# A decoder block on eight cores: the last tile of rows squared, scaled and stored in quarters

**Trace summary.** The page is one execution under the profiler, slowest core; times in us unless marked ns, Lnnn a source line. Parts: engine busy times, 40 slices in busy tenths (PEclk is TensorE's granted clock), DMA queues, the critical chain, the costliest instruction groups (busy, mean ns, idle before and its releaser), DMA issues.

```text
span 1388.4 us, 28932 instructions; the slowest of 8 cores (1372.6 to 1388.4 us)
## 1 busy us (share of the span) xinstructions
PE 1276.2 (92%) x8854; PEld 686.9 (49%) x8854; DVE 618.9 (45%) x1603; ACT 599.4 (43%) x1104; POOL 228.2 (16%) x562
## 2 busy tenths in 40 slices
PE   2699999889899998888989998999989999999997
PEld 1345556445455555655545544554444444444443
DVE  1525543565545435663342254665553333343433
ACT  2646421356465566665656512445542222111111
POOL 0000000132212203431111001344440010000000
PEclk9899999999999999998999999999999999999998
DMA  7938073400020003002100123003012395444432
GB/s 161 245 99 220 13 143 63 104 15 20 13 47 13 13 7 68 13 9 44 29 1 2 31 46 71 12 4 62 2 42 81 62 145 137 173 151 153 152 122 91
DMA packets 37583, 99.96 MB, mean 72 GB/s; under 512 B 12480, under 2 KB 27200, under 8 KB 27584
## 3 DMA queue, kind: packets, MB, share of 16 engines
q0 software_dynamic: 10992, 36.93, 15.3%
q1 hardware_dynamic: 26448, 61.19, 13.3%
HBM read 118.26 MB, written 16.78 MB: 97 GB/s over the span
## 4 chain that ended last, share of the span: by engine, by line
PE 82%; DVE 6%; DMA 4%; ACT 4%; issue 4%; DVEq 0%; SPq 0%; ACTq 0%; POOL 0%; POOLq 0%
PE bk L852 28%; PE pvt L1037 16%; PE sc L852 16%; PE sc L912 6%; PE pvt L938 6%; PE sc L915 3%; PE bk L862 3%; DMA KV<-x 2%; ACT px L1141 2%; DMA R<-w_big 1%; PE pvt L982 1%; PE pvt L877 1%; PE pvt L834 1%; PE pvt L964 1%; DVE QYA L1288 1%
## 5 line engine op out<-in xcount | busy, mean ns | idle before, releaser
L852 PE MATMUL bk<-R,HT 128*128 128x512 bf16 (+1 forms) x1968 | 495.0, 371 | 8.2 <-DMA R<-w_big 5.6
L1141 ACT ACTIVATE px<-sc 128x512 bf16<-128x512 f32 (+4 forms) x576 | 279.0, 499 | 179.6 <-PE sc L915 81.6
L852 PEld LDWEIGHTS bk<-R,HT 128*128 128x128 bf16 x1968 | 183.7, 99 | 181.8 <-issue 38.1
L912 PE MATMUL sc<-QYA,KV 128*128 128x512 bf16 (+3 forms) x544 | 180.7, 334 | 18.3 <-ACT px L1141 17.1
L852 PE MATMUL sc<-R,HT 128*128 128x512 bf16 x848 | 195.2, 384 | 0.2 <-issue 0.2
L938 PE MATMUL pvt<-KV,px 128*128 128x129 bf16 x1648 | 183.9, 223 | 2.1 <-DVE U L1268 0.8
L938 PEld LDWEIGHTS pvt<-KV,px 128*128 128x128 bf16 x1648 | 130.7, 99 | 82.7 <-issue 10.5
L852 PEld LDWEIGHTS sc<-R,HT 128*128 128x128 bf16 x848 | 81.8, 99 | 91.0 <-issue 5.0
L808 POOL TENSOR_SCALAR_AFFINE_SELECT px<-px 128x128 bf16<-128x128 bf16 x256 | 76.3, 301 | 273.5 <-ACT px L1141 269.1
L1193 DVE TENSOR_TENSOR ta<-bk,rt 128x512 f32<-128x512 f32 (+2 forms) x80 | 44.6, 558 | 130.2 <-PE bk L852 122.6
L1037 PE MATMUL pvt<-HT,QYA 128*128 128x512 bf16 x384 | 90.7, 379 | 0.0
(11 more groups left out here) (157 smaller groups left out, 1449.0 us busy)
## 6 DMA issues: line engine op xcount, KB each, us to landing
R<-w_big POOLq DMA_DIRECT2D x20, 1024.0 KB, 11.7
KV<-x SPq DMA_DIRECT2D x19, 1024.0 KB, 7.8
R<-x SPq DMA_DIRECT2D x8, 1024.0 KB, 5.6
out<-KV SPq DMA_DIRECT2D x8, 1024.0 KB, 4.0
out<-R SPq DMA_DIRECT2D x8, 1024.0 KB, 4.0
rt<-ropeA SPq DMA_DIRECT2D x64, 96.0 KB, 3.2
HT<-w_out POOLq DMA_DIRECT2D x6, 1024.0 KB, 12.2
QYA<-x SPq DMA_DIRECT2D x5, 1024.0 KB, 7.0
```

The costliest lines, as they stand in the source:

```text
L852: i = e.matmul(p.BK[b.bank][:, 0:b.w], lhsT=p.HT[:, kc, b.tt * 128:(b.tt + 1) * 128], rhs=w_[:, kc, :], start=(kc == 0), stop=(kc == 15))
L912: i = e.matmul(bank[:, s.lo:s.hi], lhsT=p.KA[u.k][:, u.br - 1, s.kt * 128:(s.kt + 1) * 128], rhs=qs, start=True, stop=not biased, skip_gro ...
L1141: e.activation(out=p.PX[s.f % NPX][0:rows, s.lo:s.hi], in_=p.BK[s.f % 2][0:rows, s.lo:s.hi], func=ACTF.Exp, scale=1.0 / math.sqrt(128.0)). ...
```

**Timings so far.**

| what | us |
|---|---|
| median of 3 runs | 1389.68 |
| lowest and highest run | 1388.79, 1526.12 |
| the profiled execution, its time | 1389.44 |
| the profiled execution, span of its slowest core (core 1) | 1388.4 |
| spans of the eight cores | 1372.6 to 1388.4 |
| busy on that core: PE, DVE, ACT | 1276.2, 618.9, 599.4 |

**Computes.**

```python
def _rmsnorm(x, g):
    xf = x.astype(jnp.float32)
    y = xf * lax.rsqrt(jnp.mean(xf * xf, axis=-1, keepdims=True) + RMS_EPS)
    return (y * g.astype(jnp.float32)).astype(x.dtype)
...
        x = x + jnp.concatenate([y_a, y_b], axis=-1) @ w_out[l]
    return _rmsnorm(x, final_g)
```

**Change tried.** The last tile alone is treated in another way; the other 15 stay as they are. Each quarter of 512 columns is squared as soon as it is added, into a column of its own of a new 128x4 tile; VectorE sums the four columns; the scaling is four instructions of 512 columns, and each quarter is stored by a DMA of its own.

```diff
+    p.SSQ = sb("ssq", [128, 4], F32)
...
+    p.act_sq4, p.dve_s4 = sem("act_sq4"), sem("dve_s4")
...
 def sync_program(p):
-    for tt in range(NT - 3, NT):
+    for tt in range(NT - 3, NT - 1):
         e.wait_ge(p.dve_y, tt + 1)
         e.dma_start(out=ov[tt], in_=p.XO[tt % 4]).then_inc(p.d_out[tt % 4], 16)
     for i in range(4):
-        e.wait_ge(p.d_out[i], 16 * (NT // 4))
+        c = slice(512 * i, 512 * i + 512)
+        e.wait_ge(p.dve_y, NT + i)
+        e.dma_start(out=ov[NT - 1][:, c], in_=p.XO[(NT - 1) % 4][:, c]).then_inc(p.d_out[(NT - 1) % 4], 16)
+    for i in range(4):
+        e.wait_ge(p.d_out[i], 16 * (NT // 4 + (3 if i == (NT - 1) % 4 else 0)))
...
 def act_program(p):
     for tt in range(NT):
+        if tt == NT - 1:
+
+            for i, blk in enumerate((3, 0, 1, 2)):
+                c = slice(blk * 512, (blk + 1) * 512)
+                e.wait_ge(p.dve_add, 4 * tt + i + 1)
+                if i == 0:
+                    e.wait_ge(p.act_s2, 2 * tt)
+                e.activation(out=p.JUNK[:, c], in_=p.XO[tt % 4][:, c], func=ACTF.Square, accum_out=p.SSQ[:, i:i + 1]
+                             ).then_inc(p.act_sq4, 1)
+            e.wait_ge(p.dve_s4, 1)
+        else:
...
+        i = e.activation(out=p.SS2[:, tt:tt + 1], in_=p.SS2[:, tt:tt + 1], func=ACTF.Sqrt, scale=1.0 / D,
+                         bias=p.EPS_T[:, 0:1])
+        i.then_inc(p.act_s2, 1)
...
 def dve_program(p):
-        e.wait_ge(p.act_s2, 2 * tt + 2)
+        if tt == NT - 1:
+            e.wait_ge(p.act_sq4, 4)
+            e.tensor_reduce(out=p.SS2[:, tt:tt + 1], in_=p.SSQ[:], op=ALU.add, axis=mybir.AxisListType.X
+                            ).then_inc(p.dve_s4, 1)
+        e.wait_ge(p.act_s2, 2 * tt + (1 if tt == NT - 1 else 2))
         e.reciprocal(out=p.RS2[:, tt:tt + 1], in_=p.SS2[:, tt:tt + 1]).then_inc(p.dve_rs2, 1)
...
+        if tt == NT - 1:
+            for i in range(4):
+                c = slice(4 * i, 4 * i + 4)
+                e.scalar_tensor_tensor(out=xs3[:, c, :], in0=xs3[:, c, :], scalar=p.RS2[:, tt:tt + 1], in1=p.FG[:, c, :],
+                                       op0=ALU.mult, op1=ALU.mult).then_inc(p.dve_y, 1)
+            break
```

More of the change, by code:

```diff
@@ L1153, in act_program @@
     for tt in range(NT):
[L1154 to L1161, removed]
+        if tt == NT - 1:
[8 more added lines that the diff above has]
+        else:
+            e.wait_ge(p.dve_add, 4 * tt + 4)
+            if tt >= 1:
+                e.wait_ge(p.act_s2, 2 * tt)
+            e.activation(out=p.JUNK, in_=p.XO[tt % 4], func=ACTF.Square, accum_out=p.SS2[:, tt:tt + 1]
+                         ).then_inc(p.act_s2, 1)
+            e.wait_ge(p.act_s2, 2 * tt + 1)
+        i = e.activation(out=p.SS2[:, tt:tt + 1], in_=p.SS2[:, tt:tt + 1], func=ACTF.Sqrt, scale=1.0 / D,
+                         bias=p.EPS_T[:, 0:1])
+        i.then_inc(p.act_s2, 1)
 def dve_program(p):
```

**Effect.** New time over old: 0.9982, so close to no change.

| what | before | after |
|---|---|---|
| median, us (23 runs each) | 1389.43 | 1387.12 |
| ratio, with 95% interval | | 0.9982 (0.9975 to 0.9988) |
| the profiled execution, its time | 1389.44 | 1387.47 |
| span of its slowest core | 1388.4 (core 1) | 1386.1 (core 6) |

The ratio leaves disturbed executions out. It is 0.18% or 2.5 us, between 1.7 and 3.5 us: faster beyond the noise, and within 2%.

What follows compares the result with a forecast made beforehand. The prediction took the end of the kernel, behind the last matmul, as bound by one unhidden serial chain of 9.2 us. Its terms, -1.3 + 0.3 + 0.25 - 1.0, about -1.8 us, took 1389.7 to 1387.9 us, range 1386.0 to 1389.8.

Steps and rivals of the forecast that it cites:

- The tail is what bounds the end, and the rest stays: Behind the last matmul one serial chain of 9.2 us, 0.7% of the time, is all the change can touch.
- The square: 1.3 us go: Last tile's square and sum read, 2.01 us: three quarters move under matmuls, about 0.5 plus 0.2 us stay.
- The sum of the four columns and its hop: 0.3 us come: Added VectorE sum behind the last square, about 0.17 us, plus an engine hop of about 0.1 us.
- The scale in quarters: 0.25 us more: Last tile's scale of 2.35 us becomes four of about 0.65 us, adding 0.25 us up to the last quarter.
- The store under the scale: 1.0 us go: Last tile's store overlaps the scaling; the last quarter lands in about 3.0 us instead of 4.0.
- The sum: -1.8 us: All tail terms together: -1.3 + 0.3 + 0.25 - 1.0, about -1.8 us.
- The predicted time, 1387.9 us: Time of the whole changed kernel: 1389.7 - 1.8 us, with a range of 1386.0 to 1389.8 us.
- The way to the other side: Last quarter stores queue and take 5 us or more, scales cost 0.8 us each: no shorter tail, about 1390.5 us.

Runs made afterwards that it cites:

- the first comparison: The whole change against the kernel before, 23 runs each: 1389.43 to 1387.12 us, ratio 0.9982.
- a second: The whole change again, unedited, on the same chip, against the same runs of the kernel before as the one with three more squares: 1385.44 against 1387.44 us, ratio 0.9987.

**Why the prediction was right, and by which of its terms.**

The main cause of the outcome (1389.43 to 1387.12 us, ratio 0.9982) is the shorter serial chain behind the last matmul: from the start of the last add to the end of the core it fell from 9.86 to 7.97 us, and both halves of the change carry it. With the squares alone in quarters the chain was 8.79 us, with the scale and stores alone 8.86 us. These 1.9 us, on the cores that end last 1.9 to 2.1, are not the whole account: about 0.35 us come back outside the cores' spans, and the first comparison shows more than is left.

- **The tail is what bounds the end, and the rest stays.** Right for the chain, wrong by 0.35 us for the rest. The prediction held that the change acts only behind the last matmul. A kernel with three useless squares added there had a chain 6.00 us longer and took 5.7 us more (3.9 to 7.6), so a microsecond there is a microsecond of the time. The new tile and semaphores by themselves gave a ratio of 1.0000 (0.9991 to 1.0009). But the prediction put everything outside the chain at nothing, and the time was 1.00 to 1.12 us longer than the longest core span in 50 executions of the kernel before, 1.37 to 1.47 us in 34 of the changed one. The kernels with only the squares or only the scale and stores in quarters do not show this (1.00 to 1.13 us), the one with squares and scale in quarters and one store does (1.35 to 1.47 us). Why is open.
- **The square: 1.3 us go.** Right: 2.01 to 0.73 us. But the agreement is luck. The prediction took 0.5 us for the last quarter's square from a row of the profile that averages five shapes (499 ns); its 128x512 activations, out of PSUM, take 597 ns, and the square takes 0.63 us. With the read of its sum it makes 0.73 us, as the read adds about 0.1 us to the chain and not the 0.2 us of the estimate. The two misses cancel. The Trainium skill, page "VectorE: DVE Perf Modes", section "The TRN2 errata — SBUF-src ops pay a fixed extra latency per instruction", gives a ScalarE operation from SBUF 224 cycles plus one for each column at 1.2 GHz, by estimate 613 ns for 512 columns and 1893 ns for 2048; the trace shows 630 and 1910 ns and so agrees within 17 ns.
- **The sum of the four columns and its hop: 0.3 us come.** Right: 0.17 + 0.08 = 0.25 us. The prediction left out that ScalarE has one wait less ahead of the square, 0.05 us.
- **The scale in quarters: 0.25 us more.** Too small: 2.74 against 2.35 us, 0.39 us. In the kernel with the scale in quarters and one store the chain was 0.39 us longer than with the squares alone, which is this cost by itself. The prediction took four times 0.65 us. In the trace the fourth quarter starts 2.00 us after the first, 0.67 us from one to the next, and then takes 0.74 us itself: the spacing was nearly right, and the full length of the last quarter was left out. The same section of that page of the Trainium skill has (N + 151)/0.96 ns for a float32 operation of two tensors, 691 ns at 512 columns, and the adds of this trace, with one operand in PSUM, show 692 ns in the median. It has no figure for the scale, which is another instruction.
- **The store under the scale: 1.0 us go.** Right in kind, too small in size: 1.2 us, shown by putting one store back (9.18 against 7.97 us). The prediction guessed 3.0 us for the last quarter from a load of 96 KB that took 3.2 us in the median; the quarter landed after 2.4 to 2.6 us and the whole tile after 3.8. The load was a poor measure, since the median of the same load was 2.4 us in the profile after. The Trainium skill, page "DMA: Bandwidth & Descriptors", section "Anatomy of one DMA — SWDGE (gpsimd) path", fits 2.0 us plus the bytes over 436 GB/s for a DMA issued by GpSimd, by estimate 4.4 us for 1 MB and 2.6 us for 256 KB; these stores, issued by SyncE, show 3.8 and 2.4 to 2.6 us, so it agrees on the small one and is 0.6 us high on the large.
- **The sum: -1.8 us.** The trace has -1.89 us for the chain; the two larger misses, 0.14 us too little for the scale and 0.2 us too little for the store, went against each other. With the 0.35 us outside the spans the account is 1.5 us, or 1.5 to 1.8 us with the chains of the cores that end last. Measured were 2.5 us (1.7 to 3.5) in the first comparison and 1.8 us (0.4 to 3.1) in a second. The second agrees; the first is at least 0.7 us over the account, and only the low end of its interval meets it. No run explains this surplus: chance may be all of it, but some tenths of a microsecond ahead of the tail are not ruled out.
- **The predicted time, 1387.9 us.** It came out at 1387.12. Of the difference of 0.8 us, 0.3 us lie in the starting point: the sum was taken from a median of three runs, 1389.68 us, where 23 runs gave 1389.43. The other 0.5 us are part of the surplus just named: the median fell by 2.3 us and not by 1.8. That 0.35 us were missing from the sum does not show in the result, because the measured fall was larger than the account; this is luck.
- **The way to the other side.** It needed last quarters that take 5 us or more and quartered scales of 0.8 us. Neither came: 2.4 to 2.6 us on the core that ended last, up to about 3.4 us on cores that ended early, and 0.67 us from one scale to the next, 0.74 us for one.

**What to carry to other kernels.**

Behind the last matmul the engines work one after another, so cutting the last tile lets each take its part under the one before; on this chain a sum worked out ahead from rows of the profile gave 1.8 us where 1.89 were measured, with misses that partly cancelled. Each cut has a price, here 0.13 us for each further VectorE instruction, and it is paid back only if what comes behind can start on the pieces: the quartered scale alone cost 0.39 us, and with quartered stores it gained 0.8 to 1.0 us. A mean of a row that mixes shapes is no price for one of them. When the gain is under the scatter of the runs (three of the seven intervals for this kernel and its variants hold 1), measure it by the length of the chain on all cores, and test separately, with a cost large enough to be seen, that the chain counts in full. Then compare the time with the longest span as well: here the changed kernel gave back 0.35 us that no chain shows.

**What the runs showed of the hardware.**

- The length of the tail to the end of the scale is the same within 0.01 us on all eight cores of a profile (5.95 before, 5.27 after), while the cores' spans differ by 15.8 us in the profile before. All the scatter lies ahead of the tail or in the landing of the stores.
- Four scales of 128x512 behind one another take 0.74 us each, but each starts 0.67 us after the one before, so that they overlap by 0.07 us; one of 128x2048 takes 2.35 us.
- The time less the longest span was 1.0 to 1.1 us in five of the kernels and 1.35 to 1.47 us in the two with squares and scale in quarters, in every execution. What makes it so was not tried.
- One store of 1 MB was even before: 3.88 to 3.95 us from the end of the scale to the end of the core. In the kernel with everything in quarters but the store it reached 4.06 and 4.23 us on the two cores that ended first. Four stores of 256 KB varied more: 2.45 to 3.58 us in one profile of the changed kernel. In both of its profiles the values of about 3.5 us were on cores that ended early (by 1375.3 us), and the core that ended last had 2.73 and 2.48 us. What makes them so was not tried.
